# Which engine copies the experts' down product out of PSUM, and where in its program

## The chip, the cores and the metric

The kernel runs on one core of one Trainium2 chip, in one launch. The metric is device time in microseconds (us), as the median of several runs. The core has TensorE (PE, matrix products), VectorE (DVE), ScalarE (ACT), GpSimd (POOL) and SyncE (SP, which issues most of the DMAs). Each runs its own instructions in order, and they wait for each other on semaphores.

## The reference, cut to what matters

A first block (sparse attention, gated MLP, mixture of experts) is followed by a second block (dilated attention, forgetting attention and two SwiGLU stages) over 512 tokens of width 1024, in float32. The change lies in the mixture of experts of the first block. Each token goes to two of 32 experts:

```python
def hier_moe(h, rg_w, rg_b, re_w, re_b, w_gate, w_up, w_down):
...
    for e in range(N_EXPERTS):
        he = jax.nn.silu(h @ w_gate[e]) * (h @ w_up[e])
        y = y + comb[:, e:e + 1] * (he @ w_down[e])
    return y
```

`w_gate[e]` and `w_up[e]` are 1024x256 each, `w_down[e]` is 256x1024.

## The kernel before

The kernel does not compute every expert for every token. The router's result is made into a list of jobs of at most 64 rows (R = 64), each with one expert; an expert with more than 64 rows has more than one job. In the execution shown there are 36 jobs. Jobs alternate between two sets of buffers, b = 0 and 1; their number is only known at run time, so most of them run in loops of two jobs, with the first and last ones written out.

One job j goes through these steps:

- GpSimd gathers the rows of the job from DRAM (`xg`), TensorE turns them, and scalar and vector split them into a high and a low part (`xt`), side by side: 64 columns each, so that one product computes both.
- SP loads the expert's weights into `w_ring[b]` (gate, up, down: 1 MB each, L672, L675, L678). A slot is loaded again once vector has split it (semaphore `m_low`), or once the down product has used it (`m_down`).
- Scalar copies the gate and up halves, rounded, into `up_high` (L1984, one instruction for each half), and vector subtracts to get `up_low` (L2553, one for each half).
- TensorE multiplies (`up`, L1292 with `up_high`, L1297 with `up_low`) into the PSUM bank `G[b]`: 64 rows from the high part and 64 lower rows from the low part of the activations.
- Scalar copies the 64 lower rows out (`lower`, L2005, in its function `gate`), vector adds the upper ones to them (`gated`, L2280, in two halves: gate, up), scalar takes the silu of the gate half (`sg`, L2007), and vector multiplies it by the up half (`he`, L2277).
- TensorE turns `he` (`turn_he`, L1279; L1335 is one small product ahead of the last), scalar copies the turned rows (`het`, L1979), and TensorE multiplies by the down weights (`down`, L1313) into `G[2]`, partitions 0 to 63, and `G[3]`, partitions 64 to 127.
- Two copies of 64x512 take the down product out into `y_out[:, b]` (`out`, L2706 and L2707, on vector); the second one counts up `m_y`. GpSimd scatters them to `d_y` in DRAM (`scatter`, L3100 copies the row numbers, L3104 issues the DMA).

The order of each engine's work is written by hand. TensorE computes `up` of job j before `down` of job j - 1, with the last of the eight `up_high` products of job j held until `he` of job j - 1 is there. A period of scalar is `gate(j - 1)`, the gate half of `up_high` for job j + 1, the rows of job j + 1, `het` of job j - 1, and the up half of `up_high` for job j + 1. A period of vector is `inner(j - 1)` (add, add, multiply), `out(j - 2)`, the gate half of `up_low` for job j + 1, the rows of job j + 1, and the up half.

`out(j)` waits for the down product of job j and for the scatter that last read the same half of `y_out`, two jobs before. TensorE's `down` of job j + 1 waits for `m_y`, that is, for `out(j)`.

At the end of the stage vector runs `inner` and `out` of the last jobs, with the split of the next stage's first weight block (L2283) between the last two `out`. Scalar runs the last `gate`, its part of the same split (L1730), the last `het` and `root_table` (L1761, a change of the activation table). After its last scatter has landed vector counts itself through (`phase_mark`); SP waits until PE, ACT and DVE have all done so and then reads `d_y` back (`y_in`, L741). The sum into `X`, a norm and the second block follow.

Of the kernel before, what the change touches and what calls it, by code (L numbers as in the profile page):

```python
# [24 lines left out]
ACT = mybir.ActivationFunctionType  # L25
# [25 lines left out]
R = 64  # L51
# [38 lines left out]
def two_blocks_kernel(nc, a):  # L90
    ctx = ExitStack()

    def at(name, kb, shape, dt=F32):
        return nc.alloc_sbuf_tensor_at(name, shape, dt, offset=int((kb + 16) * 1024))
# [146 lines left out]
    y_out = at("y_out", AR + 88, [R, 2, D])  # L241
# [48 lines left out]
    G = bank[0:4]  # L290
# [7 lines left out]
    def sem(name):  # L298
        return ctx.enter_context(nc.semaphore(name))
# [106 lines left out]
    m_scat0 = sem("m_scat0")  # L406
    m_scat1 = sem("m_scat1")
# [7 lines left out]
    m_down = sem("m_down")  # L415
    m_y = sem("m_y")
# [1302 lines left out]
    def _(act):  # L1719
        def phase_mark():  # L1720
            act.drain().then_inc(phase_done, 1)
# [5 lines left out]
        def split_high(n, slot, uses):  # L1727

            act.wait_ge(raw_loaded[slot], 32 * uses)
            act.activation(w_high[:, slot, :], raw[:, slot, :], ACT.Copy).then_inc(high_done, 1)  # L1730
# [28 lines left out]
        def root_table():  # L1759

            act.activation(eps_root[:, :], eps_col[:, :], ACT.Sqrt)  # L1761
# [54 lines left out]
        for i in range(2):  # L1816
            for m in range(2):
                j = 8 + 2 * i + m
# [26 lines left out]
        with act.Fori(0, 2) as it:  # L1845
            for c in range(2):
                for m in range(2):
                    j = 20 + 2 * c + m
# [128 lines left out]
        def turned_he(j):  # L1977
            act.wait_ge(m_he_turned, j + 1)
            act.activation(het[:, :, :], SB[0][:, 0:2 * R].rearrange("p (c n) -> p c n", c=2), ACT.Copy)\  # L1979
               .then_inc(m_het, 1)  # L1980
# [6 lines left out]
        def up_next(j, b, uses, q):  # L1987
            act.wait_ge(m_up[b][q], 16 * uses)
            if q == 0 and (not isinstance(j, int) or j >= 2):
                act.wait_ge(m_gu, j - 1)  # L1990
            up_part(w_ring[b], b, q)

        def rows_high(j, b):
            act.wait_ge(m_turned, j + 1)
            if not isinstance(j, int) or j >= 2:
                act.wait_ge(m_gu, j - 1)
            act.activation(xt[:, b, :, 0:R], TB[b][:, :].rearrange("p (k n) -> p k n", k=KD), ACT.Copy)\
               .then_inc(m_xt_high, 1)

        def gate(j, b):  # L2000

            act.wait_ge(m_gu, j + 1)
            if not isinstance(j, int) or j >= 1:
                act.wait_ge(m_gated, 2 * j)
            act.activation(lower[:, :], G[b][R:2 * R, :], ACT.Copy).then_inc(m_lower, 1)  # L2005
            act.wait_ge(m_gated, 2 * j + 1)
            act.activation(sg[:, :], gated[:, 0:FE], ACT.Silu).then_inc(m_silu, 1)  # L2007

        for q in range(2):
            up_next(1, 1, 1, q)  # L2010
# [6 lines left out]
        n_less = act.value_load(trips[0:1, 1:2], min_val=NE // 2 - 1, max_val=TRIPS - 1)  # L2017
        n_less2 = act.value_load(trips[0:1, 2:3], min_val=NE // 2 - 2, max_val=TRIPS - 2)

        def period(j, b, uses):  # L2020

            gate(j - 1, 1 - b)
            up_next(j + 1, 1 - b, uses, 0)
            rows_high(j + 1, 1 - b)
            turned_he(j - 1)
            up_next(j + 1, 1 - b, uses, 1)

        rows_high(1, 1)
        period(1, 1, 1)
        with act.Fori(1, n_less) as i:  # L2030
            period(2 * i, 0, i + 1)
            period(2 * i + 1, 1, i + 1)
        period(2 * n_less2 + 2, 0, n_less2 + 2)
        gate(2 * n_less2 + 2, 0)
        turned_he(2 * n_less2 + 2)
        gate(2 * n_less2 + 3, 1)

        split_high(B_DIL, B_DIL % 2, B_DIL // 2 + 1)
        turned_he(2 * n_less2 + 3)
        root_table()  # L2040
        phase_mark()
        for t in range(NT - 1):
# [217 lines left out]
    def _(dve):  # L2260
# [9 lines left out]
        def step(ins):  # L2270

            steps[0] += 1
            ins.then_inc(dve_step, 1)
            dve.wait_ge(dve_step, steps[0])

        def mul(out, x, y):
            return dve.tensor_tensor(out=out, in0=x, in1=y, op=ALU.mult)  # L2277

        def add(out, x, y):
            return dve.tensor_tensor(out=out, in0=x, in1=y, op=ALU.add)  # L2280

        def sub(out, x, y):
            return dve.tensor_tensor(out=out, in0=x, in1=y, op=ALU.subtract)  # L2283
# [282 lines left out]
        def row(i):  # L2566
            return rv[:, i, :]
# [113 lines left out]
        m_scat = [m_scat0, m_scat1]  # L2681
        m_gath = [m_gath0, m_gath1]

        def rows(j, b):
            dve.wait_ge(m_xt_high, j + 1)
            sub(xt[:, b, :, R:2 * R], TB[b][:, :].rearrange("p (k n) -> p k n", k=KD),
                xt[:, b, :, 0:R].bitcast(F32)).then_inc(m_xt, 1)

        def inner(j, b):
            dve.wait_ge(m_lower, j + 1)  # L2690
            for q in range(2):
                half = slice(FE * q, FE * q + FE)
                add(gated[:, half], lower[:, half], G[b][0:R, half]).then_inc(m_gated, 1)
            dve.wait_ge(m_silu, j + 1)
            dve.wait_ge(m_gated, 2 * j + 2)
            mul(he[:, :], sg[:, :], gated[:, FE:2 * FE]).then_inc(m_he, 1)

        def up_next(j, b, q):
            dve.wait_ge(m_high, 2 * j + q - 1)
            up_part(w_ring[b], b, q)  # L2700

        def out(j, b, i):
            dve.wait_ge(m_down, j + 1)
            if not isinstance(i, int) or i:
                dve.wait_ge(m_scat[b], 16 * i)
            dve.tensor_copy(y_out[:, b, 0:512], G[2][0:R, :])  # L2706
            dve.tensor_copy(y_out[:, b, 512:1024], G[3][R:2 * R, :]).then_inc(m_y, 1)  # L2707

        def period(j, b, i=None):
            inner(j - 1, 1 - b)  # L2710
            if i is not None:
                out(j - 2, b, i)
            up_next(j + 1, 1 - b, 0)
            rows(j + 1, 1 - b)
            up_next(j + 1, 1 - b, 1)
# [6 lines left out]
        up_next(1, 1, 0)  # L2722
        up_next(1, 1, 1)
        period(1, 1)
        dve.wait_ge(rt_tables, 1)
        n_trips = dve.value_load(trips[0:1, 0:1], min_val=NE // 2, max_val=TRIPS)
        n_less = dve.value_load(trips[0:1, 1:2], min_val=NE // 2 - 1, max_val=TRIPS - 1)
        n_less2 = dve.value_load(trips[0:1, 2:3], min_val=NE // 2 - 2, max_val=TRIPS - 2)
# [5 lines left out]
        step(dve.reciprocal(row(7), row(6)))  # L2734
        step(mul(gate_w[:, 0, :], row(7), row(2)))
        step(mul(gate_w[:, 1, :], gate_w[:, 0, :], row(5)))
        period(2, 0, 0)
        period(3, 1, 0)
        with dve.Fori(2, n_less) as i:
            period(2 * i, 0, i - 1)  # L2740
            period(2 * i + 1, 1, i - 1)
        period(2 * n_less2 + 2, 0, n_less2)
        inner(2 * n_less2 + 2, 0)
        out(2 * n_less2 + 1, 1, n_less2)
        inner(2 * n_less2 + 3, 1)
        out(2 * n_less2 + 2, 0, n_less)
        dve.wait_ge(high_done, B_DIL + 1)
        sub(w_low[:, B_DIL % 2, :], raw[:, B_DIL % 2, :], w_high[:, B_DIL % 2, :].bitcast(F32)).then_inc(low_done, 1)
        out(2 * n_less2 + 3, 1, n_less)

        for b in range(2):
            dve.wait_ge(m_scat[b], 16 * n_trips)
            dve.tensor_copy(y_out[:, b, 0:1], G[2][0:R, 0:1])
            dve.wait_ge(m_gath[b], 16 * n_trips + 16)
            dve.tensor_copy(xg[:, b, 0:1], G[2][0:R, 0:1])
# [234 lines left out]
        def add_fox(g):  # L2990

            half, t, _, _ = out_group(g)
            dve.wait_ge(bo_out, g + 1)
            x = X[:, t, 512 * half:512 * half + 512]
            if g >= 8:

                dve.wait_ge(bo_free, g - 7 if g < 16 else 8 + 4 * half + t + 1)
            add(x, G[2 + g % 2][:, :], x).then_inc(bo_free, 1)
# [18 lines left out]
        for g in range(16, 24):  # L3017
            add_fox(g)
            half, t, _, _ = out_group(g)
            if half and t:  # L3020
                norm_tile(6 * NT + t - 1, t - 1, xn)
# [210 lines left out]
```

## Time and profile before

| What | Value |
|---|---|
| Median of 3 runs | 2417.89 us (2415.9 to 2420.76) |
| The profiled execution: its time | 2420.1 us |
| The profiled execution: its span | 2418.2 us, 31089 instructions |
| Busy, share of the span: PE, DVE, ACT, POOL | 95%, 41%, 40%, 39% |
| The expert loop: `y_out` copies | 433.8 us to 726.8 us, 36 pairs |
| Bytes moved from 440 us to 720 us | 107.11 MB, mean 383 GB/s |
| The same over the whole span | 316.25 MB, mean 131 GB/s |

The span is one execution, taken by the hardware profiler; its time also has what lies before the first and after the last instruction. Busy shares are means over the whole span, and the expert loop is about an eighth of it. A wait in the profile is the idle time of an engine just before an instruction, put down to what ended it; an idle time on an engine that does not set the pace costs nothing.

### The profile page before, as it was taken

How to read it: one execution, taken by the hardware profiler on the slowest of the kernel's cores; microseconds unless marked ns; L12 is line 12 of the kernel's file. 1: busy time of each engine (PE TensorE's matmuls, PEld its weight loads, DVE VectorE, ACT ScalarE, POOL GpSimd, SP SyncE). 2: the span in 40 equal slices, each digit the busy share in tenths (PEclk: the TensorE clock that was granted, in tenths of full speed). 3: DMA queues.
4: the chain of work that ended last, by engine and by line, in shares of the span. 5: the costliest groups of instructions: out<-in, count | busy, mean ns of one | idle time of the engine just before them, and what ended most of it. 6: DMA issues, size and time to landing. Idle time of an engine off the chain costs nothing.

```text
span 2418.2 us, 31089 instructions
## 1 busy us (share of the span) xinstructions
PE 2305.2 (95%) x11628; PEld 1872.7 (77%) x11628; DVE 979.5 (41%) x1631; ACT 968.9 (40%) x1611; POOL 945.1 (39%) x757
## 2 busy tenths in 40 slices
PE   7999998888888999999998899999999999999998
PEld 6886786444446998899987778888878887888887
DVE  4377445888884233363335621111321124211113
ACT  3344523666663344343343432222344444322223
POOL 4441241535552433333332145454432222544542
PEclk9999999999999999999999999999999999999999
DMA  5521146999983422312322133333232211233332
GB/s 180 170 76 47 40 156 226 356 391 399 387 322 116 146 84 96 102 53 70 105 86 73 36 92 101 99 93 105 88 106 87 70 53 53 87 105 91 101 98 85
DMA packets 210268, 316.25 MB, mean 131 GB/s; under 512 B 20640, under 2 KB 140192, under 8 KB 200304
## 3 DMA queue, kind: packets, MB, share of 16 engines
q1 hardware_dynamic: 202416, 301.98, 36.5%
q0 software_dynamic: 7744, 12.76, 1.6%
q8 instruction: 76, 1.25, 0.2%
q14 instruction: 32, 0.26, 0.0%
HBM read 300.89 MB, written 22.71 MB: 134 GB/s over the span
## 4 chain that ended last, share of the span: by engine, by line
PE 77%; DVE 6%; issue 5%; DMA 5%; ACT 3%; POOL 2%; SPq 1%; DVEq 0%; ACTq 0%; POOLq 0%
PE bank L873 21%; PE bank L875 21%; PE bank L874 21%; DMA w_ring<-in_w_gate 4%; PE bank L1493 2%; PE bank L1125 2%; POOL w_low L3036 2%; DVE up_low L2553 2%; PE bank L912 1%; PE bank L1104 1%; PE bank L1470 1%; PE bank L1115 1%; PE bank L1480 1%; ACT up_high L1984 1%; PE bank L1297 1%
## 5 line engine op out<-in xcount | busy, mean ns | idle before, releaser
L3036 POOL TENSOR_TENSOR w_low<-raw,w_high 128x512 fp32r<-128x512 f32 x568 | 743.4, 1340 | 1180.7 <-ACT w_high L1730 1148.8
L873 PE MATMUL bank<-h_high,w_high 128*128 128x512 f32 x1088 | 430.8, 396 | 2.3 <-DVE h_low L2297 2.3
L875 PE MATMUL bank<-h_high,w_low 128*128 128x512 f32 x1088 | 425.5, 391 | 0.0
L874 PE MATMUL bank<-h_low,w_high 128*128 128x512 f32 x1088 | 425.1, 391 | 0.0
L1730 ACT ACTIVATE w_high<-raw 128x2048 fp32r<-128x2048 f32 x145 | 276.9, 1909 | 246.8 <-PE bank L875 233.8
L873 PE MATMUL bank<-w_high,h_high 128*128 128x512 f32 (+2 forms) x832 | 328.2, 394 | 13.6 <-ACT qk L2065 4.1
L875 PE MATMUL bank<-w_high,h_low 128*128 128x512 f32 (+2 forms) x832 | 312.3, 375 | 0.0
L874 PE MATMUL bank<-w_low,h_high 128*128 128x512 f32 (+2 forms) x832 | 312.3, 375 | 0.0
L873 PEld LDWEIGHTS bank<-h_high,w_high 128*128 128x128 f32 x1088 | 205.3, 189 | 47.1 <-DVE h_low L2297 6.1
L875 PEld LDWEIGHTS bank<-h_high,w_low 128*128 128x128 f32 x1088 | 205.0, 188 | 43.6
L874 PEld LDWEIGHTS bank<-h_low,w_high 128*128 128x128 f32 x1088 | 205.3, 189 | 40.4
L873 PEld LDWEIGHTS bank<-w_high,h_high 128*128 128x128 f32 x832 | 204.9, 246 | 29.3 <-DVE h_low L2297 4.6
L875 PEld LDWEIGHTS bank<-w_high,h_low 128*128 128x128 f32 x832 | 204.9, 246 | 12.3
L874 PEld LDWEIGHTS bank<-w_low,h_high 128*128 128x128 f32 x832 | 206.1, 248 | 10.7
L2553 DVE TENSOR_TENSOR up_low<-w_ring,up_high 128x2048 fp32r<-128x2048 f32 x70 | 160.2, 2290 | 25.2 <-ACT up_high L1984 24.4
L2277 DVE TENSOR_TENSOR gu<-silu,bank 128x512 f32<-128x512 f32 x44 | 30.3, 688 | 321.4 <-ACT silu L2177 321.4
L2177 ACT ACTIVATE silu<-bank 128x512 f32<-128x512 f32 x44 | 26.3, 598 | 333.1 <-PE bank L875 333.1
L2280 DVE TENSOR_TENSOR X<-bank,X 128x512 f32<-128x512 f32 x96 | 65.8, 690 | 210.5 <-PE bank L875 210.2
L1984 ACT ACTIVATE up_high<-w_ring 128x2048 fp32r<-128x2048 f32 x70 | 133.8, 1913 | 23.9 <-DMA w_ring<-in_w_gate 20.7
L2119 ACT ACTIVATE dsc<-dsc,nmx 128x128 f32<-128x128 f32 (+1 forms) x192 | 81.8, 428 | 138.9 <-DVE nmx L2910 138.9
L873 PE MATMUL bank<-w_high,act_high 128*128 128x512 f32 x352 | 136.9, 389 | 0.0
L874 PE MATMUL bank<-w_low,act_high 128*128 128x512 f32 x352 | 136.9, 389 | 0.0
(378 smaller groups left out, 3371.3 us busy)
## 6 DMA issues: line engine op xcount, KB each, us to landing
raw<-in_ffn_w_gu SPq DMA_DIRECT2D x88, 512.0 KB, 4.5
raw<-in_a_w_in SPq DMA_DIRECT2D x72, 512.0 KB, 4.6
w_ring<-in_w_gate SPq DMA_DIRECT2D x35, 1024.0 KB, 10.1
w_ring<-in_w_up SPq DMA_DIRECT2D x35, 1024.0 KB, 12.3
w_ring<-in_w_down SPq DMA_DIRECT2D x35, 1024.0 KB, 9.2
raw<-in_ffn_w_down SPq DMA_DIRECT2D x40, 512.0 KB, 4.6
raw<-in_w_in SPq DMA_DIRECT2D x34, 512.0 KB, 4.6
raw<-in_b_w_in SPq DMA_DIRECT2D x24, 512.0 KB, 4.6
```

The lines of the kernel that those rows point to most:

```text
L873: pe.matmul(out, sta[0], mov[0], start=start, stop=False)
L874: pe.matmul(out, sta[0], mov[1], start=False, stop=False)
L875: return pe.matmul(out, sta[1], mov[0], start=False, stop=stop)
L1125: last = pe.matmul(G[qt % 2][:, h * DH:(h + 1) * DH], pt_[:, u % deep, kt * P:(kt + 1) * P], v_[:, kt, h * DH:(h + 1) * DH], start=(kt == ...
L1493: last = pe.matmul(G[t % 2][:, h * DH:(h + 1) * DH], dPT[:, u % 3, o:o + P], dV[:, v % 2, kt, h * DH:(h + 1) * DH], start=(z == 0), stop=( ...
L1730: act.activation(w_high[:, slot, :], raw[:, slot, :], ACT.Copy).then_inc(high_done, 1)
L1984: act.activation(up_high[:, b, :, FE * q:FE * q + FE], ring[:, q, :].rearrange("p (k n) -> p k n", k=KD), ACT.Copy).then_inc(m_high, 1)
L2119: last = act.activation(dsc[:, u % 3, e * w:(e + 1) * w], dsc[:, u % 3, e * w:(e + 1) * w], ACT.Exp, bias=nmx[:, col:col + 1], accum_out=s ...
L2277: return dve.tensor_tensor(out=out, in0=x, in1=y, op=ALU.mult)
L2280: return dve.tensor_tensor(out=out, in0=x, in1=y, op=ALU.add)
L2553: dve.tensor_tensor(out=up_low[:, b, :, FE * q:FE * q + FE], in0=ring[:, q, :].rearrange("p (k n) -> p k n", k=KD), in1=up_high[:, b, :, F ...
L3036: last = pool.tensor_tensor(out=w_low[:, slot, cols], in0=raw[:, slot, cols], in1=w_high[:, slot, cols].bitcast(F32), op=ALU.subtract)
```

## The change

Scalar, and no longer vector, copies the down product out of PSUM. `out(j - 2)` stands in scalar's `gate(j - 1)`, after the copy `lower` of job j - 1 and ahead of its silu, with the waits that it had on vector. To do so the first two periods are written out ahead of scalar's loop, and the last three `out` follow at the end; the very last stands behind `het` and ahead of `root_table`. Vector keeps none of the copies; at its end it waits for `m_y` before it waits for the last scatters.

```diff
-        def gate(j, b):
+        def gate(j, b, between=None):
...
             act.activation(lower[:, :], G[b][R:2 * R, :], ACT.Copy).then_inc(m_lower, 1)
+            if between:
+                between()
             act.wait_ge(m_gated, 2 * j + 1)
             act.activation(sg[:, :], gated[:, 0:FE], ACT.Silu).then_inc(m_silu, 1)
+
+        m_scat = [m_scat0, m_scat1]
+
+        def out(j, b, i):
+            act.wait_ge(m_down, j + 1)
+            if not isinstance(i, int) or i:
+                act.wait_ge(m_scat[b], 16 * i)
+            act.activation(y_out[:, b, 0:512], G[2][0:R, :], ACT.Copy)
+            act.activation(y_out[:, b, 512:1024], G[3][R:2 * R, :], ACT.Copy).then_inc(m_y, 1)
...
-        def period(j, b, uses):
-
-            gate(j - 1, 1 - b)
+        def period(j, b, uses, i=None):
+
+            gate(j - 1, 1 - b, None if i is None else lambda: out(j - 2, b, i))
...
-        with act.Fori(1, n_less) as i:
-            period(2 * i, 0, i + 1)
-            period(2 * i + 1, 1, i + 1)
-        period(2 * n_less2 + 2, 0, n_less2 + 2)
-        gate(2 * n_less2 + 2, 0)
+        period(2, 0, 2, 0)
+        period(3, 1, 2, 0)
+        with act.Fori(2, n_less) as i:
+            period(2 * i, 0, i + 1, i - 1)
+            period(2 * i + 1, 1, i + 1, i - 1)
+        period(2 * n_less2 + 2, 0, n_less2 + 2, n_less2)
+        gate(2 * n_less2 + 2, 0, lambda: out(2 * n_less2 + 1, 1, n_less2))
         turned_he(2 * n_less2 + 2)
-        gate(2 * n_less2 + 3, 1)
+        gate(2 * n_less2 + 3, 1, lambda: out(2 * n_less2 + 2, 0, n_less))
 
         split_high(B_DIL, B_DIL % 2, B_DIL // 2 + 1)
         turned_he(2 * n_less2 + 3)
+        out(2 * n_less2 + 3, 1, n_less)
         root_table()
...
-        def out(j, b, i):
-            dve.wait_ge(m_down, j + 1)
-            if not isinstance(i, int) or i:
-                dve.wait_ge(m_scat[b], 16 * i)
-            dve.tensor_copy(y_out[:, b, 0:512], G[2][0:R, :])
-            dve.tensor_copy(y_out[:, b, 512:1024], G[3][R:2 * R, :]).then_inc(m_y, 1)
-
-        def period(j, b, i=None):
+        def period(j, b):
             inner(j - 1, 1 - b)
-            if i is not None:
-                out(j - 2, b, i)
             up_next(j + 1, 1 - b, 0)
...
         inner(2 * n_less2 + 2, 0)
-        out(2 * n_less2 + 1, 1, n_less2)
         inner(2 * n_less2 + 3, 1)
-        out(2 * n_less2 + 2, 0, n_less)
         dve.wait_ge(high_done, B_DIL + 1)
         sub(w_low[:, B_DIL % 2, :], raw[:, B_DIL % 2, :], w_high[:, B_DIL % 2, :].bitcast(F32)).then_inc(low_done, 1)
-        out(2 * n_less2 + 3, 1, n_less)
-
+
+        dve.wait_ge(m_y, 2 * n_less2 + 5)
```

## Rows read from the trace of the kernel before

**Rows 1.** Timeline, one period: start us, us, engine, line, work [idle before].

```profile
448.65 0.42 ACT L2007 ACTIVATE sg<-gated 64x256 f32<-64x256 f32 x1 [2.39 <-DVE gated L2280]
448.98 1.90 ACT L1984 ACTIVATE up_high<-w_ring 128x2048 fp32r<-128x2048 f32 x1
...
450.26 0.69 DVE L2707 COPY y_out<-bank 64x512 f32<-64x512 f32 x1
...
450.90 2.29 DVE L2553 TENSOR_TENSOR up_low<-w_ring,up_high 128x2048 fp32r<-128x2048 f32 x1
...
452.44 1.94 PE L1313 MATMUL bank<-w_ring,het 128*64 128x512 f32 x8
...
453.49 0.59 ACT L2005 ACTIVATE lower<-bank 64x512 f32<-64x512 f32 x1
453.84 2.28 DVE L2553 TENSOR_TENSOR up_low<-w_ring,up_high 128x2048 fp32r<-128x2048 f32 x1
454.04 2.89 POOL L3104 DMA_INDIRECT d_y<-y_out,scatter_rows  x1 [0.80 <-POOL scatter_rows L3100]
...
456.04 0.74 DVE L2280 TENSOR_TENSOR gated<-lower,bank 64x256 f32<-64x256 f32 x2
...
456.47 0.42 ACT L2007 ACTIVATE sg<-gated 64x256 f32<-64x256 f32 x1 [2.39 <-DVE gated L2280]
```

**Rows 2.** The L2007 instructions from 440 us to 735 us.

```profile
L2007 ACT ACTIVATE sg<-gated x34: 416/416/418, 440.8 to 721.3; 64x256 f32<-64x256 f32 x34
```

**Rows 3.** Waits from 440 us to 725 us: total us, times, longest.

```profile
ACT sg L2007 <- DVE gated L2280: 76.2, 34, 2.4
...
ACT up_high L1984 <- DMA w_ring<-in_w_gate: 20.7, 23, 1.9
```

**Rows 4.** DMA queues and issues, 440 us to 720 us.

```profile
q1 hardware_dynamic: 17894, 99.58, 91.2%
q0 software_dynamic: 5120, 7.53, 7.9%
...
w_ring<-in_w_gate SPq DMA_DIRECT2D x31, 1024.0 KB, 10.1
w_ring<-in_w_up SPq DMA_DIRECT2D x31, 1024.0 KB, 12.3
```

**Rows 5.** Busy us: PE, PEld, DVE, ACT, POOL; clock; DMA share; GB/s.

```profile
580.00:620.00 40.00, 33.40 (x156) 19.27 (x156) 34.55 (x39) 26.32 (x29) 21.22 (x20) 1.00 1.02 404
```

**Rows 6.** Timeline of two later stretches, PE and ACT.

```profile
569.40 2.34 PE L1313 MATMUL bank<-w_ring,het 128*64 128x512 f32 x8
...
573.00 1.91 ACT L1984 ACTIVATE up_high<-w_ring 128x2048 fp32r<-128x2048 f32 x1 [0.23 <-DMA w_ring<-in_w_gate]
...
582.85 1.91 ACT L1984 ACTIVATE up_high<-w_ring 128x2048 fp32r<-128x2048 f32 x1 [1.91 <-DMA w_ring<-in_w_gate]
```

**Rows 7.** The y_out tile: time from its DMA's issue to landing.

```profile
DMA to landing us min/median/max: 2.1/7.6/9.4
```

**Rows 8.** Timeline of the end of the expert stage.

```profile
720.06 1.94 PE L1313 MATMUL bank<-w_ring,het 128*64 128x512 f32 x8
...
721.32 0.42 ACT L2007 ACTIVATE sg<-gated 64x256 f32<-64x256 f32 x1 [0.48 <-DVE gated L2280]
...
723.86 1.28 ACT L1761 ACT_TABLE_LOAD   x1
...
724.08 1.94 PE L1313 MATMUL bank<-w_ring,het 128*64 128x512 f32 x8 [1.16 <-ACT het L1979]
...
725.16 0.20 ACT L1761 ACTIVATE eps_root<-eps_col 128x1 f32<-128x1 f32 x1
726.06 0.68 DVE L2706 COPY y_out<-bank 64x512 f32<-64x512 f32 x1 [0.19 <-PE bank L1313]
...
728.63 0.91 POOL L3104 DMA_INDIRECT d_y<-y_out,scatter_rows  x1 [0.85 <-POOL scatter_rows L3100]
...
731.06 4.49 SPq L741 DMA_DIRECT2D y_in<-d_y  x8
```

More of the change, by code:

```diff
@@ L2736, in _ @@
         step(mul(gate_w[:, 1, :], gate_w[:, 0, :], row(5)))
-        period(2, 0, 0)
-        period(3, 1, 0)
+        period(2, 0)
+        period(3, 1)
         with dve.Fori(2, n_less) as i:
-            period(2 * i, 0, i - 1)
-            period(2 * i + 1, 1, i - 1)
-        period(2 * n_less2 + 2, 0, n_less2)
+            period(2 * i, 0)
+            period(2 * i + 1, 1)
+        period(2 * n_less2 + 2, 0)
         inner(2 * n_less2 + 2, 0)
-        out(2 * n_less2 + 1, 1, n_less2)
         inner(2 * n_less2 + 3, 1)
-        out(2 * n_less2 + 2, 0, n_less)
         dve.wait_ge(high_done, B_DIL + 1)
         sub(w_low[:, B_DIL % 2, :], raw[:, B_DIL % 2, :], w_high[:, B_DIL % 2, :].bitcast(F32)).then_inc(low_done, 1)
-        out(2 * n_less2 + 3, 1, n_less)
+        dve.wait_ge(m_y, 2 * n_less2 + 5)
         for b in range(2):
```

## The prediction, made before the result was known

> **What bounds the kernel now.** The profiled execution took 2420.1 us, its span 2418.2 us (1.9 us lie around it); the median of the runs is 2417.89 us. All sums below are made against 2420.1 and then carried to the median. About 0.2% (4.8 us) is what a measurement of this kernel tells from no change.
>
> The change touches only the expert loop, so I first read its timeline for one period, to see in which order the engines release each other [rows 1]. In that period scalar's silu runs at 448.65 and again at 456.47: 7.82 us. The chain between them: scalar splits the next gate half (448.98 + 1.90 = 450.88), vector subtracts (450.90 to 453.19), vector does the row difference, subtracts the up half (453.84 to 456.12), adds `gated` (456.04), and silu follows. The reader should see two things. Vector's copies of the down product end at 450.95, just as scalar's split ends at 450.88: the subtraction at 450.90 would have waited for scalar anyway. And scalar, after its copy `lower` (453.49 + 0.59 = 454.08), stands idle for 2.39 us until vector's add.
>
> Second, is that chain the pace? The silus run from 440.8 to 721.3, 34 of them [rows 2]: 280.5 / 33 = 8.50 us a period, 0.68 us more than the period above. The waits say where that goes: scalar's split of the gate half waited for its weights 23 times, 20.7 us in all [rows 3], 20.7 / 33 = 0.63 us a period. And the queues say why they are late: the weight queue took 91.2% of the sixteen engines' time in this stretch and the row transfers 7.9%, together 99.1% [rows 4]. A load of 1 MB lands 10.1 us (gate) or 12.3 us (up) after its issue [rows 4], longer than a period of 8.50 us, so the next ones are already queued behind it. The weight transfers set the pace of the loop; the engine chain is next, 0.68 us a period behind; and vector's copies are on neither.
>
> **The change part by part.**
>
> *Vector loses two copies a period.* 0.68 us [rows 8] + 0.69 us [rows 1] = 1.37 us, 36 times, 49.3 us of busy time. It is worth nothing: the subtraction behind them begins when scalar's gate split ends, at 450.88 against 450.95 for the copies [rows 1]. At most it gains that difference, 0.07 us a period, 33 x 0.07 = 2.3 us, and only if the transfers did not set the pace. I take 0 and keep -2.3 us as the lower end.
>
> *Scalar gains the same two copies, ahead of its silu.* `lower` is the same operation on the same shape (64x512 from PSUM, 0.59 us, [rows 1]), so the pair costs 1.18 us without overlap; with the semaphore work I take 1.20 us. 36 x 1.20 = 43 us of scalar time, into an engine that is busy 26.32 of 40 us [rows 5]; with five periods' copies, 32.3 of 40.
>
> *The new wait.* The copies need the previous job's down product. On scalar, behind that wait, stand the silu, both weight splits, the row copy and the copy of the turned activations; for the silu wait vector's product and then TensorE. In the period shown the down product ends at 452.44 + 1.94 = 454.38 [rows 1], after `lower`. The handover I take from vector's own copy at the end of the stage, which starts 0.04 us after its product (724.08 + 1.94 = 726.02, then 726.06, [rows 8]), so 0.05. The copies would run 454.43 to 455.63. The silu cannot start before 456.47, when vector has added. That leaves 0.84 us of slack; the 2.39 us hole is the cover, and if it were gone each period would lose 1.20 us. As the split, the down product and the subtractions all hang on the same gate split, the hole moves with a late weight load and does not shrink.
>
> There are exceptions. At 569.40 the down product takes 2.34 us and ends at 571.74 [rows 6]; the copies would end at 572.99, the silu at 573.41, and the gate split that started at 573.00 would start near 573.45, 0.45 us late. But the next split waited 1.91 us for weights [rows 6], which swallows this. I count 0.
>
> *The wait for the earlier scatter moves to scalar too.* Half of `y_out` is reused two jobs later. The scatter of the copies that end at 450.95 is issued at 454.04 [rows 1] and lands at most 9.4 us after its issue [rows 7], at 463.44. With the change those copies would already be done one period earlier than 455.63, at 447.81, 3.1 us ahead of now, and the reuse starts at 454.43 + 7.82 = 462.25. Even a scatter issued one us earlier than now, not three, would land at 462.44 and fit the slack. Issued no earlier at all, it holds the copies 463.44 - 462.25 = 1.19 us, 0.35 us past the slack. I take 0 and keep 0.35 us for the 10 periods that did not wait for a gate load (33 less 23, [rows 3]), 3.5 us, as upper end.
>
> *Other queues.* GpSimd waits for the same count, which comes earlier, and the bytes are unchanged. TensorE's down product waits for buffers that are empty before the silu of the same period. SP's weight loads wait for the subtractions and the down products, which keep their times. The two first periods are written out instead of looped, with the same instructions.
>
> *The end of the stage.* Here the cover is missing. For the last job vector has no weights to split, and the silu runs at 721.32, while the down product of the job before ends only at 720.06 + 1.94 = 722.00 [rows 8]. With the change: copies 722.05 to 723.25, silu at 723.25, 1.93 us late. The last down product shifts from 724.08 to 726.01, ends at 727.95, and scalar copies it from 728.00 to 729.20. GpSimd issues the last scatter now at 728.63, held by its own previous scatter and not by vector's copy (726.06 + 0.68 + 0.69 = 727.43) [rows 8]. With the change it waits for scalar: 729.25, 0.62 us late, and SP's reads of `d_y` start at 731.06 + 0.62 = 731.68 instead. What follows hangs on these reads. Bounds: if two scalar copies overlap by a tenth twice over and the handover is free, +0.3 us; if GpSimd pays its 0.85 us [rows 8] between release and issue again, +1.4 us. I take +0.6, the plain sum.
>
> The switch of scalar's table also moves behind the last copies. In the trace it takes 1.28 us and the next instruction starts 725.16 - 723.86 = 1.30 us after it [rows 8], so from 729.20 scalar is through at 729.20 + 1.30 + 0.20 = 730.70. SP's reads start after every engine has reported; 731.68 covers it by 1.0 us. The Trainium skill (ScalarE: Activation LUTs, What ACT_TABLE_LOAD costs) adds a drain of about 1.38 us to such a switch. The trace shows no gap of that size here; by the page, as an estimate, scalar would report at 732.1 and the end would be +1.0 in place of +0.6.
>
> Sum: 0 (vector) + 0 (scalar in the loop) + 0.6 (end) = +0.6 us: 2420.7 on the profiled execution, 2418.5 on the median.
>
> **The rivals.**
>
> *Vector was the limit: faster.* For it: vector is the busiest of the three elementwise engines, 34.55 of 40 us [rows 5], and the scatters start up to 3 us earlier and spread the transfers. Against it: the subtraction is released by scalar's split [rows 1], and the transfers are at 99.1% [rows 4]. If the earlier scatters let every weight load come in time, the loop would fall to the chain's 7.82 us: 33 x 0.68 = 22 us, 2396 us.
>
> The Trainium skill (DMA: Bandwidth & Descriptors, Specifications) gives a fabric ceiling of 435 GB/s, against 404 in the stretch read [rows 5]; by that figure, as an estimate, 7% would be left in the queue, but no row here shows more over such a stretch.
>
> *Scalar's silu becomes late: slower.* For it: scalar now waits for two things ahead of the silu, and everything it does next is behind it. It decides once the silu slips by more than the 0.68 us a period that the weight loads leave. That is a hold of 0.84 + 0.68 = 1.52 us, a scatter that lands 0.33 us later than 463.44. If it landed 1 us later than that, the silu would slip 1.35 us: 33 x (1.35 - 0.68) + 0.6 = +23 us, 2441 us. Against it: 9.4 us is the slowest landing of 36, and the scatters should start earlier.
>
> **How the numbers follow.** The forecast (+0.6, end bounds +0.3 to +1.4) has 85%; vector as the limit 5%; scalar late 10%. The first lies within 0.2%, the second is faster, the third slower. The runs before spread from 2415.9 to 2420.76 around 2417.89. The range takes the two loop bounds: 2418.5 - 2.3 - 2.0 (that spread) is 2414.2, and 2417.89 + 1.4 + 3.5 is 2422.8; I round out to 2414 and 2423. The two rivals stay outside, 15%.
>
> **What would show it.** Right: two 64x512 copies of some 0.59 us on scalar between `lower` and the silu; silus still 8.5 us apart; waits for the gate load still near 20 us; transfers still near 99%; vector idle about 1.3 us more before its first subtraction, released by the gate split; the last silu some 1.9 us and the `d_y` reads some 0.6 us later against the split of the last gate half. Wrong: a silu released by a scalar copy in most periods, scalar idle on a scatter, or silus under 8 us apart throughout.

## The result, and the profile after

The changed kernel took 2421.9 us (median of 20 runs, 2415.26 to 2426.7), the kernel before 2418.13 us (20 runs, 2414.5 to 2421.01): ratio 1.0016 [1.001, 1.0023], +3.8 us by the medians. That is inside the range and inside the 0.2% called no change, but the interval leaves out zero, and +3.8 is not the +0.6 of the sum.

The two profiled executions lie the other way: 2419.64 us after (span 2417.8), 2420.1 us before. The loop's first product starts at 413.77 us after and at 418.03 us before, ahead of anything that the change touches. So spans say nothing here; I compare stretches.

One period after, from the timeline, in the columns of [rows 1]:

```profile
447.89 1.94 PE L1313 MATMUL bank<-w_ring,het 128*64 128x512 f32 x8
...
448.97 0.59 ACT L2005 ACTIVATE lower<-bank 64x512 f32<-64x512 f32 x1
...
449.88 0.59 ACT L2017 ACTIVATE y_out<-bank 64x512 f32<-64x512 f32 x1 [0.31 <-PE bank L1313]
...
450.48 0.60 ACT L2018 ACTIVATE y_out<-bank 64x512 f32<-64x512 f32 x1
...
451.83 0.42 ACT L2009 ACTIVATE sg<-gated 64x256 f32<-64x256 f32 x1 [0.76 <-DVE gated L2294]
...
454.09 2.29 DVE L2567 TENSOR_TENSOR up_low<-w_ring,up_high 128x2048 fp32r<-128x2048 f32 x1 [1.28 <-ACT up_high L1984]
```

The pair (449.88 to 451.08) stands in scalar's hole, 0.05 us behind the down product (449.83), and scalar still waits 0.76 us for vector's add. Vector waits 1.28 us for scalar's split where its own copies used to be.

The silu (L2009) and the waits of the loop after, which answer to [rows 2, 3]:

```profile
L2009 ACT ACTIVATE sg<-gated x34: 402/417/419, 436.4 to 719.1; 64x256 f32<-64x256 f32 x34
```

```profile
DVE up_low L2567 <- ACT up_high L1984: 70.1, 32, 3.0
...
ACT sg L2009 <- DVE gated L2294: 32.1, 32, 1.1
...
ACT up_high L1984 <- DMA w_ring<-in_w_gate: 25.4, 28, 1.7
...
ACT y_out L2017 <- PE bank L1313: 4.6, 5, 2.2
```

The silus are (719.1 - 436.4) / 33 = 8.57 us apart, 2.2 us more over the 33 than before; 1.8 us of that is the last silu alone, which comes late (see the end of the stage). Scalar's wait for the add fell from 76.2 us to 32.1: the 44 us of copies came out of idle time. In the loop the copies had a wait of their own on the down product in three periods of this stretch, 0.4 us at most; the other two of the five waits, 1.28 and 2.21 us, are those of the last two jobs. The wait for weights is there as before, and so are the queues, the answer to [rows 4] (the loop ends 4 us earlier in this execution, so the stretch to 720 us holds less of it):

```profile
q1 hardware_dynamic: 17588, 98.21, 89.6%
q0 software_dynamic: 5200, 7.58, 8.1%
```

The end of the stage after, which answers to [rows 8]. It is read from the start of the last gate split (704.76 here, 708.78 before):

```profile
704.76 1.92 ACT L1984 ACTIVATE up_high<-w_ring 128x2048 fp32r<-128x2048 f32 x1 [0.47 <-DMA w_ring<-in_w_gate]
...
717.98 0.59 ACT L2017 ACTIVATE y_out<-bank 64x512 f32<-64x512 f32 x1 [1.28 <-PE bank L1313]
...
719.08 0.40 ACT L2009 ACTIVATE sg<-gated 64x256 f32<-64x256 f32 x1
...
720.07 0.33 PE L1335 MATMUL bank<-cst 128*64 128x64 f32 x2 [2.22 <-DVE he L2291]
...
721.82 1.94 PE L1313 MATMUL bank<-w_ring,het 128*64 128x512 f32 x8 [1.16 <-ACT het L1979]
...
724.40 0.59 ACT L2018 ACTIVATE y_out<-bank 64x512 f32<-64x512 f32 x1
...
725.01 1.28 ACT L1761 ACT_TABLE_LOAD   x1
...
725.76 0.91 POOL L3107 DMA_INDIRECT d_y<-y_out,scatter_rows  x1 [4.37 <-ACT y_out L2018]
...
726.30 0.20 ACT L1761 ACTIVATE eps_root<-eps_col 128x1 f32<-128x1 f32 x1
...
728.20 4.44 SPq L741 DMA_DIRECT2D y_in<-d_y  x8
```

From the gate split to the last silu 14.32 us against 12.54, to the last down product 17.06 against 15.30, to the last scatter's issue 21.00 against 19.85, to the reads of `d_y` 23.44 against 22.28. TensorE sat idle for 2.22 us, waiting for the last `he`. That row becomes important below.

### The profile page after: what moved, and what is told of

Read it like the earlier page. It is cut to its first block, busy times and chain, and to the rows that moved or that the text cites. A ratio compares the mean times of both kernels' runs of the same rounds, so it can differ in the third digit from the quotient of the medians.

```text
span 2417.8 us, 31081 instructions
## 1 busy us (share of the span) xinstructions
PE 2299.8 (95%) x11628; PEld 1869.0 (77%) x11628; DVE 930.3 (38%) x1559; ACT 1010.5 (42%) x1683; POOL 907.2 (38%) x757
## 4 chain that ended last, share of the span: by engine, by line
PE 77%; DMA 6%; issue 6%; DVE 5%; ACT 4%; POOL 2%; SPq 1%; DVEq 0%; ACTq 0%; POOLq 0%
PE bank L873 21%; PE bank L875 21%; PE bank L874 21%; DMA w_ring<-in_w_gate 6%; PE bank L1493 2%; PE bank L1125 2%; POOL w_low L3039 2%; PE bank L912 1%; PE bank L1104 1%; PE bank L1470 1%; PE bank L1313 1%; PE bank L1115 1%; DVE up_low L2567 1%; PE bank L1480 1%; ACT up_high L1984 1%
## 5 line engine op out<-in xcount | busy, mean ns | idle before, releaser
L873 PE MATMUL bank<-h_high,w_high 128*128 128x512 f32 x1088 | 430.0, 395 | 2.3 <-DVE h_low L2311 2.3
L873 PE MATMUL bank<-w_high,h_high 128*128 128x512 f32 (+2 forms) x832 | 328.5, 395 | 13.0 <-ACT qk L2079 4.5
L873 PEld LDWEIGHTS bank<-h_high,w_high 128*128 128x128 f32 x1088 | 204.8, 188 | 46.8 <-DVE h_low L2311 6.1
L873 PEld LDWEIGHTS bank<-w_high,h_high 128*128 128x128 f32 x832 | 205.2, 247 | 29.2 <-ACT qk L2079 4.8
L873 PE MATMUL bank<-w_high,act_high 128*128 128x512 f32 x352 | 136.9, 389 | 0.0
```

The lines of the kernel that those rows point to most:

```text
L873: pe.matmul(out, sta[0], mov[0], start=start, stop=False)
```

## The experiments

The theory after the result: the loop is untouched and the whole loss is at the end of the stage, in the order of scalar's last steps. The rivals: the copies slow the loop a little in every period; the two periods written out ahead of scalar's loop cost something; it is only scatter between runs.

Two things are read of each kernel: the timed ratio, and stretches of its one profiled execution. The table has them all. "Loop" runs from the loop's first product to the start of the last gate split; "reads" from there to the first read of `d_y`; "next stage" from there to the hundredth product behind the next stage's first (L873); "end" is the sum of the last two; "down" is the last down product.

| Kernel | ratio [95%] | loop | reads | next stage | end | down |
|---|---|---|---|---|---|---|
| before | 1 | 290.75 | 22.28 | 39.30 | 61.58 | 1.94 |
| e2_loop_only | 1.0002 [0.9991, 1.0014] | 290.41 | 22.15 | 39.28 | 61.42 | 1.94 |
| e4_peel_only | 1.0 [0.999, 1.001] | 292.00 | 22.28 | 39.14 | 61.41 | 1.94 |
| e9_half_before | 0.9928 [0.9911, 0.9945] | 270.00 | 22.26 | 39.54 | 61.80 | 1.94 |
| after | 1.0016 [1.001, 1.0023] | 290.99 | 23.44 | 39.75 | 63.19 | 1.94 |
| e1_again | 1.0013 [1.0002, 1.0024] | 289.44 | 25.18 | 40.47 | 65.66 | 3.68 |
| e3_end_only | 1.0015 [1.0003, 1.0026] | 290.65 | 23.60 | 39.61 | 63.21 | 1.94 |
| e7_copies_x2 | 1.0006 [0.9993, 1.0018] | 289.53 | 25.24 | 40.30 | 65.54 | 3.68 |
| e10_half_after | 0.9921 [0.9902, 0.994] | 266.05 | 25.16 | 40.35 | 65.51 | 3.68 |
| e11_fill_end | 1.0004 [0.9996, 1.0013] | 289.91 | 23.49 | 39.40 | 62.89 | 1.94 |
| e5_end_order | 0.9998 [0.9988, 1.0007] | 289.74 | 21.35 | 39.54 | 60.89 | 1.94 |
| e6_end_shared | 1.0006 [0.9996, 1.0016] | 289.68 | 22.15 | 39.39 | 61.53 | 1.94 |
| e12_end_shared2 | 0.9988 [0.998, 0.9997] | 290.15 | 20.95 | 39.25 | 60.20 | 1.94 |
| e8_copies_x3 | 1.04 [1.0377, 1.0423] | 378.34 | 29.24 | 38.67 | 67.91 | 3.09 |

### e1, e2, e3, e4: which part costs

The change again, unaltered:

> The changed kernel once more, unaltered. Theory A (the end of the stage alone, 1.2 us, and scatter between executions): 1.000 to 1.001 of the kernel before. Theory B (the whole 0.16% is real, part of it outside the end of the stage): 1.001 to 1.002, with a stage of the experts at least 2.5 us longer than before between the first product of the expert loop and SP's reads of d_y. In the first profile that stretch was 313.03 us before and 314.43 us after.

Only the loop's copies on scalar, the last two pairs on vector as before:

```diff
-        gate(2 * n_less2 + 3, 1, lambda: out(2 * n_less2 + 2, 0, n_less))
+        gate(2 * n_less2 + 3, 1)
...
-        out(2 * n_less2 + 3, 1, n_less)
         root_table()
...
```

> Scalar makes the copies of all jobs but the last two, which vector makes as before. Theory A: the loop costs nothing, so 1.000 (within 0.0005) and SP's reads of d_y at most 22.5 us after the split of the last gate half begins (22.28 before, 23.44 after). Theory B (the loop itself pays): 1.0008 or more.

Only the last two pairs on scalar, in the kernel before:

```diff
-        gate(2 * n_less2 + 3, 1)
+        gate(2 * n_less2 + 3, 1, lambda: out(2 * n_less2 + 2, 0, n_less))
...
         turned_he(2 * n_less2 + 3)
+        out(2 * n_less2 + 3, 1, n_less)
         root_table()
...
```

> Only the copies of the last two jobs go to scalar, as in the change. Theory A: +1.2 us, 1.0005, and SP's reads of d_y about 23.4 us after the split of the last gate half begins. Theory B: the same +1.2 us, less than half of the 3.8 us of the whole change.

Only scalar's first two periods written out, in the kernel before:

```diff
-        with act.Fori(1, n_less) as i:
+        period(2, 0, 2)
+        period(3, 1, 2)
+        with act.Fori(2, n_less) as i:
```

> The kernel before with scalar's first two looped periods written out, as the change does, and no copy moved. Theory A and B: 1.000 (within 0.0005). Theory C (the longer program of scalar, by its place in memory or its loading, costs the rest): 1.0005 to 1.001.

The change cost 1.0013 again. Its end alone cost 1.0015, the loop alone 1.0002 and the written-out periods 1.0000, both with intervals across 1. The loops in the table differ by 2.6 us (289.44 to 292.00) with no order by kernel. The loss is at the end: the end alone has all of it, and with three kernels whose intervals lie above 1 it is not scatter. For the two rivals in the loop no cost shows, but their intervals reach to 1.0014 and 1.0010, so the times alone don't exclude a small part there. But the reads are only 1.16 us (after) and 1.32 us (e3) later than before, not 3.8, where I had expected 1.0005 of e3.

What else is lost showed in the trace of e1. Its end, from the timeline:

```profile
717.65 0.33 PE L1335 MATMUL bank<-cst 128*64 128x64 f32 x2 [2.22 <-DVE he L2291]
...
719.40 3.68 PE L1313 MATMUL bank<-w_ring,het 128*64 128x512 f32 x8 [1.01 <-ACT het L1979]
...
725.09 0.91 POOL L3107 DMA_INDIRECT d_y<-y_out,scatter_rows  x1 [6.11 <-ACT y_out L2018]
```

The same down product takes 3.68 us and not 1.94. The busy view of that stretch of e1 (PE, PEld, DVE, ACT, POOL, then the granted clock, DMA share, GB/s):

```profile
717.90:724.00 6.10, 4.98 (x13) 1.65 (x12) 2.29 (x1) 2.11 (x4) 1.08 (x2) 0.50 0.02 3
```

and of the like stretch of the changed kernel's own profile:

```profile
720.00:726.00 6.00, 4.67 (x17) 2.02 (x18) 2.57 (x4) 3.73 (x5) 1.34 (x3) 1.00 0.03 6
```

The granted clock is 0.50, the 1.2 GHz level, behind an idle time of 2.22 us on TensorE. With the same idle time it stayed at 1.00, the 2.4 GHz level, in the other execution. Of the five profiled executions with the changed end (after, e1, e3, e7, e10) three have the slow product; of the eight with another end, or with more products in it (e11), none has. (e8 has the changed end too, but its clock falls in the loop already, so it is not counted.)

### e5, e6, e12: the order of the end

The copies stay on scalar, but the silu of the last job goes ahead of the copies of the job before, and `het` ahead of the next stage's split:

```diff
-        gate(2 * n_less2 + 3, 1, lambda: out(2 * n_less2 + 2, 0, n_less))
-        split_high(B_DIL, B_DIL % 2, B_DIL // 2 + 1)
-        turned_he(2 * n_less2 + 3)
+        gate(2 * n_less2 + 3, 1)
+        out(2 * n_less2 + 2, 0, n_less)
+        turned_he(2 * n_less2 + 3)
+        split_high(B_DIL, B_DIL % 2, B_DIL // 2 + 1)
         out(2 * n_less2 + 3, 1, n_less)
```

> All copies stay on scalar; at the end scalar takes the last silu ahead of the copies of the job before, then these copies, the last het, and only then the split of the next stage. Theory D (the end pays because scalar holds the last silu behind a down product, and TensorE idles longer): SP's reads of d_y begin 21.4 us after the last gate split begins (23.44 with the change, 22.28 before) and the time is 1.000 or below. Rival E (scalar's copies at the end cost by themselves, wherever they stand): 1.001 or more, as with the change.

The end of e5, from the timeline:

```profile
715.50 0.42 ACT L2009 ACTIVATE sg<-gated 64x256 f32<-64x256 f32 x1 [0.48 <-DVE gated L2294]
...
716.30 0.59 ACT L2017 ACTIVATE y_out<-bank 64x512 f32<-64x512 f32 x1 [0.39 <-PE bank L1313]
...
716.51 0.33 PE L1335 MATMUL bank<-cst 128*64 128x64 f32 x2 [0.34 <-DVE he L2291]
...
718.04 1.94 PE L1313 MATMUL bank<-w_ring,het 128*64 128x512 f32 x8 [0.94 <-ACT het L1979]
...
721.98 0.91 POOL L3107 DMA_INDIRECT d_y<-y_out,scatter_rows  x1 [2.27 <-ACT y_out L2018]
```

The silu is released by vector again and precedes the copies, TensorE's idle time ahead of L1335 is 0.34 us and not 2.22, the reads come at 21.35 us, and no loss is left: 0.9998 [0.9988, 1.0007]. Every copy is still on scalar, so the order, not the engine, was the cost. Two steps changed places at once (the silu and the copies, `het` and the split); what each of them gives is not separated.

Next, in the kernel before (its pairs on vector): `het` ahead of the split, and the last pair shared, one copy on each engine; vector's subtraction for the next stage behind its copy.

```diff
-        split_high(B_DIL, B_DIL % 2, B_DIL // 2 + 1)
         turned_he(2 * n_less2 + 3)
...
+        act.activation(y_out[:, 1, 0:512], G[2][0:R, :], ACT.Copy).then_inc(m_y, 1)
+        split_high(B_DIL, B_DIL % 2, B_DIL // 2 + 1)
...
-        sub(w_low[:, B_DIL % 2, :], raw[:, B_DIL % 2, :], w_high[:, B_DIL % 2, :].bitcast(F32)).then_inc(low_done, 1)
-        out(2 * n_less2 + 3, 1, n_less)
...
+        dve.tensor_copy(y_out[:, 1, 512:1024], G[3][R:2 * R, :]).then_inc(m_y, 1)
+        sub(w_low[:, B_DIL % 2, :], raw[:, B_DIL % 2, :], w_high[:, B_DIL % 2, :].bitcast(F32)).then_inc(low_done, 1)
```

> The kernel before with the end reordered: last het ahead of the next stage's split, the last copies one on scalar and one on vector at the same time, vector's subtraction behind them. Theory D: reads of d_y about 20.7 us after the last gate split begins, 1.6 us less than before, 0.9993 plus or minus 0.0005. Rival F (what follows the reads swallows it): the first split-weight product of the next stage keeps its distance from the last gate split, 1.000.

The reads came at 22.15 us, hardly ahead of before. Why, from its timeline:

```profile
723.95 0.91 POOL L3110 DMA_INDIRECT d_y<-y_out,scatter_rows  x1 [1.38 <-DVE y_out L2752]
...
724.99 2.29 DVE L2286 TENSOR_TENSOR w_low<-raw,w_high 128x2048 fp32r<-128x2048 f32 x1 [1.81 <-ACT w_high L1730]
...
727.72 4.17 SPq L741 DMA_DIRECT2D y_in<-d_y  x8
```

The last scatter was early, but the subtraction (to 727.28) now stood ahead of vector's report, for which SP waits. So the subtraction was put behind the report:

```diff
-        sub(w_low[:, B_DIL % 2, :], raw[:, B_DIL % 2, :], w_high[:, B_DIL % 2, :].bitcast(F32)).then_inc(low_done, 1)
...
         phase_mark()
+        sub(w_low[:, B_DIL % 2, :], raw[:, B_DIL % 2, :], w_high[:, B_DIL % 2, :].bitcast(F32)).then_inc(low_done, 1)
```

> As e6, with vector's subtraction for the next stage behind its report. Theory D: the reads of d_y begin 20.7 us after the last gate split begins, 1.6 us less than before: 0.9993, the subtraction being hidden up to the next stage's first product. Rival F: the next stage's first product with split weights stays where it was, 1.000.

```profile
724.95 0.69 DVE L2752 COPY y_out<-bank 64x512 f32<-64x512 f32 x1 [2.12 <-PE bank L1313]
...
725.03 0.59 ACT L2041 ACTIVATE y_out<-bank 64x512 f32<-64x512 f32 x1 [2.55 <-PE bank L1313]
...
726.42 0.91 POOL L3110 DMA_INDIRECT d_y<-y_out,scatter_rows  x1 [1.38 <-DVE y_out L2752]
...
728.91 2.29 DVE L2286 TENSOR_TENSOR w_low<-raw,w_high 128x2048 fp32r<-128x2048 f32 x1
728.99 3.06 SPq L741 DMA_DIRECT2D y_in<-d_y  x6
```

In this timeline of e12 the two copies run side by side and the reads follow 20.95 us after the gate split, 1.33 us sooner than before. At 0.9988 [0.998, 0.9997] this version is faster than the kernel before, by 2.7 us of the medians, and so than the changed one.

### e7, e8: how much room scalar has

The pair is made two times, or three, with a wait between, for all jobs but the last two (`more=False`); for two times:

```diff
-        def out(j, b, i):
+        def out(j, b, i, more=True):
...
+            if more:
+                act.activation(y_out[:, b, 0:512], G[2][0:R, :], ACT.Copy)
+                act.activation(y_out[:, b, 512:1024], G[3][R:2 * R, :], ACT.Copy).then_inc(m_part, 1)
+                act.wait_ge(m_part, 1 * j + 9)
             act.activation(y_out[:, b, 0:512], G[2][0:R, :], ACT.Copy)
...
```

> The changed kernel with the pair of scalar copies made twice in every period of the loop (and a wait between the pairs), not at the end. Theory A: the hole left ahead of the silu is 1.0 us and the extra pair some 1.3, so the silu slips 0.3 us, which the weight loads hide: within 0.2% of the change. Rival (no slack is left, scalar is the pace): +43 us.

> The same with the pair made three times. Theory A: the silu slips 2.6 - 1.0 = 1.6 us a period, of which the weight loads hide 0.6: 33 x 1.0 = +33 us against the change, and no more waits for the gate load. Rival (scalar was the pace): +86 us.

A second pair cost nothing: the loop took 289.53 us beside the change's own 290.99, the whole 1.0006 [0.9993, 1.0018] beside 1.0016. (This kernel has the changed end as well, and by its interval alone that end's loss could not be told from none.) A period of e7, where four copies stand in a row:

```profile
587.10 0.59 ACT L2018 ACTIVATE y_out<-bank 64x512 f32<-64x512 f32 x1
...
588.94 0.59 ACT L2022 ACTIVATE y_out<-bank 64x512 f32<-64x512 f32 x1
...
589.44 0.40 ACT L2009 ACTIVATE sg<-gated 64x256 f32<-64x256 f32 x1
...
590.19 1.91 ACT L1984 ACTIVATE up_high<-w_ring 128x2048 fp32r<-128x2048 f32 x1 [0.35 <-DMA w_ring<-in_w_gate]
```

The silu now stands directly behind the copies, and the next split still waits for its weights. The third pair cost 95 us over e7, nearly three times what I expected. The busy view of e8, and a period of its timeline:

```profile
500.00:560.00 60.00, 49.02 (x186) 27.11 (x185) 33.48 (x33) 44.94 (x62) 11.28 (x20) 0.80 0.87 313
```

```profile
586.62 0.40 ACT L2009 ACTIVATE sg<-gated 64x256 f32<-64x256 f32 x1
...
587.64 0.50 PE L1292 MATMUL bank<-up_high,xt 128*128 128x512 f32 x1 [2.25 <-DVE he L2298]
...
588.33 3.40 PE L1297 MATMUL bank<-up_low,xt 128*128 128x512 f32 x8
...
591.66 2.20 PE L1313 MATMUL bank<-w_ring,het 128*64 128x512 f32 x8
...
593.91 0.59 ACT L2018 ACTIVATE y_out<-bank 64x512 f32<-64x512 f32 x1 [1.46 <-PE bank L1313]
...
597.47 0.40 ACT L2009 ACTIVATE sg<-gated 64x256 f32<-64x256 f32 x1
```

The silus are 11.39 us apart, as the mean of 32 periods (10.85 us in the one shown). The late silu leaves TensorE idle for 2.25 us, the granted clock falls to 0.80 on average, and the eight products of L1297 take 3.40 us where the changed kernel needs 2.09 to 2.12. So the down product ends later, and the copies wait for it (1.46 us): the delay feeds itself. The move has put a ring into one period: silu, `he`, TensorE's products, the down product, the copies, and then the next job's silu. (On vector the copies stood behind `he`, so the same ring had two periods.) Its length is 10.85 us here; with L1297 at 2.12 us and the down product at 1.94 us, their lengths in the changed kernel, it would be 9.31 us, an estimate, still above the period of 8.5 us. With the copies taking 1.20 us and not the 3.56 us from 593.91 to 597.47 it would be some 7 us, which is why the change itself does not show it. The DMA share is down to 0.87; the transfers no longer set the pace. That the clock makes the rest of the excess is argued from this one trace, not shown.

### e9, e10: without the transfer bound

Half the columns of `w_down` are not loaded in the loop, in the kernel before and in the changed one, so half of each down product comes from weights loaded earlier:

```diff
-            down(w_ring[b], e, m_dn[b])
+            sp.dma_start(w_ring[b][:, 2, :].rearrange("p (k n) -> p k n", k=2)[:, :, 0:512],
+                         expert("w_down", e, 2)[:, :, 0:512]).then_inc(m_dn[b], 16)
```

> The kernel before with half of each down weight block not loaded in the loop (columns 512 to 1023 keep an older job's weights, so half of the down product is another one): 2.5 in place of 3 MB a job. Theory A (weight loads set the pace, the engine chain of 7.82 us is next): silus about 7.85 us apart, about 20 us faster, almost no waits for the gate load. Rival (the engines set the pace already): no change.

> The changed kernel with the same half left out. Theory A: with the loads out of the way the loop goes by the chain in both, and the copies are not on it: loop within 2.3 us of the run before it, silus about 7.8 us apart, the end as slow as with the change. Rival B (vector was the limit behind the loads): silus 1.3 us closer than there, 43 us. Rival C (scalar late): silus later than there.

The busy view of e9, and then of e10:

```profile
560.00:620.00 60.00, 55.23 (x266) 31.75 (x265) 57.86 (x60) 41.19 (x47) 47.61 (x31) 1.00 0.97 361
```

```profile
560.00:620.00 60.00, 55.57 (x264) 31.47 (x264) 47.52 (x48) 51.64 (x63) 36.79 (x31) 1.00 0.97 361
```

With a sixth of the weights' bytes gone the loops fall to 270.00 and 266.05 us, 20.8 and 24.9 us shorter: the transfers did set the pace. What tells it is this and the wait for weights, which in e9, from 440 us to 680 us, is nearly gone:

```profile
ACT up_high L1985 <- DMA w_ring<-in_w_gate: 2.8, 7, 0.6
```

The busy share of the queues doesn't tell it: it is still 0.97 here, where the engines set the pace, beside 1.02 in [rows 5]. Now vector is busy 57.86 of 60 us with the copies and 47.52 without them, and the move gains 270.00 - 266.05 = 3.95 us in the loop, more than the 2.3 us expected. That is one execution of each, and the loops of e1 to e4 differ by 2.6 us among themselves. The end takes 65.51 - 61.80 = 3.71 us back, so the times (2401.3 and 2399.61 us, two runs each) can't be told apart.

### e11: TensorE kept at work

Three products more on TensorE, ahead of its wait for the last `he`, in the changed kernel:

```diff
+        keep_clock(3)
         pe.wait_ge(m_he, 2 * n_trips)
```

> The changed kernel with three more of TensorE's filling products ahead of its wait for the last silu, where it stood idle for 2.2 us. Theory G (the idle TensorE gets half the clock at the last down product in some executions, which is the part of the cost beyond 1.7 us): the last down product takes 1.94 us, from the last gate split to the hundredth product after it 63.2 us, and 1.0007 plus or minus 0.0008. Rival: the wait for the fillers costs as much as it gives, 1.0015.

From its timeline (L902 is the line of the products; the three show as six instructions):

```profile
718.65 2.84 PE L902 MATMUL bank<-cst 128*128 128x512 f32 x6
...
722.69 1.94 PE L1313 MATMUL bank<-w_ring,het 128*64 128x512 f32 x8 [0.67 <-ACT het L1980]
...
729.06 3.02 SPq L741 DMA_DIRECT2D y_in<-d_y  x6
```

The reads are as late as in the changed kernel (23.49 us behind the gate split, 23.44 there), and still the time is 1.0004 [0.9996, 1.0013] and no longer 1.0016 [1.001, 1.0023]. The part that the order costs is still there, so what was taken back is another. The intervals overlap, so this speaks for the clock and does not prove it.

## Why the prediction was right, and where it was not

**The transfers set the pace: right.** The loop took 290.99 us against 290.75, and with a sixth of the bytes gone it fell by 20.8 us. The silus were then 7.96 us (e9) and 7.84 us (e10) apart, as means over the middle 32: the engine chain of 7.82 us, as I had read it from one period. The rival in which vector is the limit had the move save 22 us in the loop; the loop alone gave 1.0002 [0.9991, 1.0014], nothing.

**Vector's loss of copies is worth nothing: right for this kernel.** Its wait for scalar's split rose to 70.1 us, from this in the kernel before, in the same view and stretch:

```profile
DVE up_low L2553 <- ACT up_high L1984: 23.0, 25, 2.0
```

47 of the 49.3 us that left came back as idle time, some 1.4 us a period where I said 1.3. The bound of -2.3 us looks too narrow: with the transfers out of the way it was -3.95 us, by one execution of each. In e9 the subtraction hardly waits for scalar's split any more (3.6 us from 440 us to 680 us, by its waits); vector itself is full.

**Scalar's pair fits: right.** I gave it 0.84 us of slack behind the copies; the wait left in the period shown is 0.76 us. With the 0.68 us a period of the weights that makes 1.5 us before it costs anything, and e7's second pair of 1.2 us was free. Behind the third the slack is gone, as the rival in which scalar's silu is late says; its way of a late scatter did not occur (no wait of scalar for a scatter is among the listed waits of the loop).

**The end, +0.6 us: the term that was mis-sized.** The step ahead of it held: the silu came 1.78 us later against the gate split (I said 1.93), the copies 20.23 us behind it (20.42). The step that failed is the issue of the last scatter, which I put at 729.25, 0.05 us behind scalar's copy. GpSimd took 725.76 - 724.99 = 0.77 us from the end of the copy to the issue: the handover of 0.85 us that I had read in before [rows 8] and kept as the upper bound is paid each time, here and in e1, e5, e11 and e12 (0.78 us each). The reads came +1.16 us late, not +0.6.

**The rest was not in the sum at all.** I let the last down product slip by 1.93 us and asked only who waits for it, not what TensorE does meanwhile. It idles for 2.22 us, and in three of five profiled executions the clock then stood at 0.50 for some 6 us. Those three need 65.57 us from the gate split to the hundredth product (mean of 65.66, 65.54 and 65.51), the two others 63.20, and the four with the end of before 61.55 (61.58, 61.42, 61.41 and 61.80). So the late reads with what follows cost 1.65 us, and the half clock another 2.4 us where it occurs. Weighted three to two that is 1.65 + 0.6 x 2.4 = +3.1 us, beside the +3.8 timed (+2.4 to +5.6 by the interval). With the fillers of e11 the end is 62.89 us: +1.3, timed +1.0. Three of five is a small count, and what decides between the two cases stays open: the rows show the same idle time ahead of both. The mean granted clocks on record for the timed executions don't settle it. Among the changed kernel's 20, the eight at 0.992 or more took 2419.0 us in the mean and the twelve below 2423.5 us; but their mean, 0.991, is above the 0.989 of the kernel before (87 executions beside the experiments), so the changed kernel is not at half clock for longer in the mean. That the half clock falls on the end as often in the timed executions as in the five profiled ones is not shown.

**The table load stays hidden: right.** Scalar was through at 726.50, 1.7 us ahead of the reads. The Trainium skill (ScalarE: Activation LUTs, What ACT_TABLE_LOAD costs) gives 1.28 us for the load and a drain of 1.38 us behind it. The trace agrees on the load and differs on the drain: the next instruction starts at 726.30, 1.29 us after the load's start (725.01), and the measurement decides.

**The chances.** The outcome is the likeliest case. But its own range of +0.3 to +1.4 us did not hold +3.8; what held it were 3.5 us put there for a late scatter in the loop, which did not come. That the time lies inside the range is luck, and the mechanism in the loop is not.

## What to carry to other kernels

In a loop that waits for its transfers, work moves between engines for nothing until the slack behind the last wait is used up; read that slack from the wait that is left, and don't expect a gain from the engine that is freed. Then look at the iterations written out at the end, where no transfer covers anything: there the same edit put a wait for the job before ahead of the last job's critical step, and putting these steps in another order gave the loss back. Price every hand-over on such a chain as the trace shows it, and ask of each engine that will idle there what it does afterwards, TensorE above all.

## What the runs showed of the hardware that was not expected

- A TensorE idle time of 2.22 us at the end of a dense stretch was followed by a granted clock of 0.50 in three executions (a down product of 3.68 us) and of 1.00 in two (1.94 us). Idle times of 2.2 us once in every period, in e8 (48.5 us in 22 waits from 440 us to 700 us), went with a mean clock of 0.80.
- GpSimd needs 0.77 to 0.78 us from the end of the copy that releases it to the issue of its indirect DMA, though it had waited there idle for 4.37 us with the row numbers ready.
- The second pair of copies cost nothing, and the third, of 1.2 us a period, cost 95 us in all: past the slack the cost was over twice the pair's own length, with the granted clock at 0.80.
